# Norms of the first segments from the transposed tokens, transfers reordered, and low halves subtracted by GpSimd

### Which function is being tuned?

```python
def _rmsnorm(x, w):
    y = x32 * lax.rsqrt(jnp.mean(x32 * x32, axis=-1, keepdims=True) + RMS_EPS)
    return (y * w).astype(x.dtype)
...
h = _rmsnorm(x, norm1_w)
p = h @ w_in                      # split into r, k, v, xw, xa, xg and the convolution's parts
ps = _token_shift(ps, mu_shift)   # p + mu * (0.5 * (p[t-1] + p[t+1]) - p)
o_rwkv = _rwkv7_mixer(...)        # delta-rule scans over all tokens, forward and backward
x = x + concat([o_rwkv, o_conv]) @ w_out
x = x + _swiglu(_rmsnorm(x, norm2_w), ...)
return _rmsnorm(x, norm_f_w)
```

### What does the change do?

The norms of the first two segments, and those of the 16 edge tokens, are computed from the transposed tokens: ScalarE squares them, TensorE multiplies them with a matrix of ones and so has the sums of squares on all partitions at once, ScalarE takes the root and VectorE the reciprocal. The rows of these two segments are not loaded any more. The second segment's transposed tokens get a place of their own (in `KB`), so their transfers wait for nothing. The transfers are put in another order, and the rows of the later segments come in four pieces of 256 KB, between the pieces of the transposed tokens. The squares of rows are summed by 2 instructions for each segment and not by 4, at later slots. GpSimd subtracts the low halves for segments 1 to 7 (segment 0 stays with VectorE). The high halves of the four `r` weight tiles go from ScalarE to VectorE.

```diff
 # where things stand in the slots
-SCALE_AT, HIGH_AT, LOW_AT, SUM_AT = (0, 0, 1, 2, 3, 4, 7, 9), (1, 4, 7, 10), (2, 6, 9, 11), (1, 4, 4, 9)
+SCALE_AT, HIGH_AT, SUM_AT = (0, 0, 1, 2, 3, 4, 7, 9), (1, 4, 7, 10), (4, 10)
+def staged_part(n, q):
+    if n != 1:
+        return xs[:, part(q)]
+    pair = KB[q // 2]...
+def summed_at(n, c):
+    return SUM_AT[c] if n > 2 else 7 + 2 * c
 # transfers
-sp.dma_start(edge_r, d["x"][XT * P:XT * P + HALO, :])
-load_rows(0)
-ident, norm1_w, edge_x, load_x(0, 0), load_x(0, 1), w_in[0], load_x(0, 2), load_x(0, 3), chan, par, lora[0],
-w_in[1], w_in[2], load_rows(1), w_in[3], w_in[4], consts with the three masks,
-load_x(1, 0), w_in[5], ..., load_x(1, 3), w_in[8], lora[1], load_rows(2)
+load_x(0, 0), load_x(0, 1), edge_x, norm1_w, load_x(0, 2), load_x(0, 3), w_in[0], chan, par, w_in[1],
+load_x(1, 0) ... load_x(1, 3), w_in[2], lora[0], w_in[3], w_in[4], consts without masks, ident,
+w_in[5], w_in[6], load_rows(2, c, half) x4 (behind first_summed >= 2), w_in[7], w_in[8], lora[1],
+load_x(2, 0) ... load_x(2, 3), the three masks
...
 # GpSimd
-pool.wait_ge(wn_in, 32)
-edge_roots()
-roots(0)
 pool.wait_ge(edges_done, 1)
 place_edges(0)
 place_edges(1)
-roots(1)
-for n in range(2, NSEG):
-    roots(n)
-    place_edges(n)
+pool.wait_ge(idn_in, 16)
+for n in range(1, NSEG):
+    if n >= 2:
+        place_edges(n)
+    for q in range(4):
+        if q == 3 and n + 1 < NSEG:
+            roots(n + 1)
+        low_h(n, q)
+def low_h(n, q):
+    pool.wait_ge(h_hi_done, 4 * n + q + 1)
+    nc.gpsimd.tensor_tensor(inner(n, 1)[:, part(q), :], staged_part(n, q), inner(n, 0)[:, part(q), :],
+                            ALU.subtract).then_inc(h_lo_done, 1)
 # ScalarE
-act.wait_ge(edge_in, 32)
-nc.scalar.activation(edge_r, edge_r, ACT.Square, accum_out=edge_sum[0:HALO, :])
-squares(0, 0..3); high_h(0, 0); high_h(0, 1); split_w(0); high_h(0, 2); high_h(0, 3); split_w(1); squares(1, 0..3)
-split_w(2); split_w(3)
+first_squares(0, 0..3)
+nc.scalar.activation(edge_sq[:, :, :], edge_x[:, :, :], ACT.Square)
+first_roots(0); split_w(0); high_h(0, 0..3); split_w(1); first_squares(1, 0..3); split_w(2); first_roots(1)
+split_w(3)
+def first_squares(n, q):
+    nc.scalar.activation(squares_t[:, part(q), :], staged_part(n, q), ACT.Square).then_inc(first_squared, 1)
+def first_roots(n):
+    act.wait_ge(first_summed, n + 1)
+    nc.scalar.activation(spread_raw(n), first_sums(n), ACT.Sqrt, scale=1.0 / D, bias=eps[:, 0:1])
 # VectorE
+def spread_roots(n):
+    if n < 2:
+        dve.wait_ge(first_rooted, n + 1)
+        nc.vector.reciprocal(spread_raw(n), spread_raw(n)).then_inc(spread_left, 1)
...
-        for q in range(4):
-            if i == LOW_AT[q]:
-                low_h(n, q)
 # TensorE
+def first_spread(n):
+    for k in range(KT):
+        if k % KQ == 0:
+            pe.wait_ge(first_squared, 5 * n + k // KQ + 1)
+        ins = nc.tensor.matmul(first_sums(n)[:, 0:OWN], full[:, :], squares_t[:, k, :], start=k == 0, stop=k == KT - 1)
+    ...
 for slot in range(AHEAD):
     beside(slot, 0)
     beside(slot, 1)
     if slot == 0:
-        spread_roots(1)
+        first_spread(1)
```

More of the change, by code:

```diff
@@ L186, in phase_far @@
         pq = sc.ps("pq", (P, UN, C))
-        spread = sc.sb("spread", [P, OWN])
+        spread = sc.sb("spread", [P, OWN + HALO])
         xs = own_t[:, O_KD:O_KD + 2].rearrange("p n h t -> p (n h) t")
         xr = own_t[:, O_B:O_B + 2].rearrange("p n h t -> p n (h t)")
-        edge_r = rate[:, :, :].rearrange("p h t -> p (h t)")[0:HALO, :]
+        squares_t = own_t[:, O_B:O_B + 2].rearrange("p n h t -> p (n h) t")
         wn, full = sc.sb("wn", [P, KT]), sc.sb("full", [P, P])
-        sums, edge_sum, power = sc.sb("sums", [P, 2, 2]), sc.sb("edge_sum", [P, 1]), sc.sb("power", [P, 1])
+        sums, power, eps, warm = sc.sb("sums", [P, 2]), sc.sb("power", [P, 1]), sc.sb("eps", [P, 1]), sc.sb("warm", [P, 1])
         var, root, step = (sc.sb(n, [P, 2]) for n in ("var", "root", "step"))
[L196 to L202, removed]
+        diag = sc.sb("diag", [P, 2, P])
+        edge_x, edge_sq = sc.sb("edge_x", [P, KT, HALO]), sc.sb("edge_sq", [P, KT, HALO])
+        edges = sc.sb("edges", [P, 2, KT, HALO], F16)
+        xs_in, second_in = ([sc.sem(f"{n}{q}") for q in range(4)] for n in ("xs_in", "second_in"))
+        xr_in = [sc.sem(f"xr_in{c}") for c in range(2)]
+        edge_in, wn_in, idn_in, mask_in, squared, first_squared, first_summed, first_rooted, sums_read, rooted, pool_own = sc.sems(
+            "edge_in wn_in idn_in mask_in squared first_squared first_summed first_rooted sums_read rooted pool_own")
+        spread_left, scaled, h_hi_done, h_lo_done, edges_done, edged = sc.sems(
+            "spread_left scaled h_hi_done h_lo_done edges_done edged")
         const_in, par_in, lst_in, r_in, zeroed, dve_own, act_own = sc.sems("const_in par_in lst_in r_in zeroed dve_own act_own")
@@ L307, in load_w, with load_rows @@
                 sp.dma_start(wst[j % NF], d["w_in"][j]).then_inc(w_in[j % NF], 16)
[L309 to L313, removed]
+            def load_rows(n, c, half):
+                after(sp, squared, 2 * (n - 3) + c + 1)
+                if n == 2:
+                    sp.wait_ge(first_summed, 2)
+                row, at = n * OWN + c * P, slice(D // 2 * half, D // 2 * half + D // 2)
+                sp.dma_start(xr[:, c, at], d["x"][row:row + P, at]).then_inc(xr_in[c], 16)
             def load_x(n, q):
-                after(sp, h_lo_done, 4 * (n - 1) + q + 1)
-                sp.dma_start(xs[:, part(q), :], d["xT"][n][:, part(q), :]).then_inc(xs_in[q], 16)
+                if n >= 2:
+                    sp.wait_ge(h_lo_done, (0 if n == 2 else 4 * (n - 1)) + q + 1)
+                sp.dma_start(staged_part(n, q), d["xT"][n][:, part(q), :]).then_inc((second_in if n == 1 else xs_in)[q], 16)
             def load_lora(s):
@@ L331, in _, with load_first @@
-            for q in range(2, 4):
-                load_x(0, q)
+            def load_first(j):
+                sp.dma_start(wst[j], d["w_in"][j]).then_inc(w_in[j], 16)
+            load_x(0, 0)
+            load_x(0, 1)
+            sp.dma_start(whole(edge_x), d["edge_x"]).then_inc(edge_in, 16)
+            sp.dma_start(whole(wn), d["norm1_w"]).then_inc(wn_in, 16)
+            load_x(0, 2)
+            load_x(0, 3)
+            load_first(0)
             sp.dma_start(whole(chan), d["chan"]).then_inc(par_in, 16)
@@ L334, in _ @@
             sp.dma_start(whole(par), d["par"]).then_inc(par_in, 16)
+            load_first(1)
+            for q in range(4):
+                load_x(1, q)
+            load_first(2)
             sp.dma_start(whole(lst), d["lora"][0]).then_inc(lst_in, 16)
[L336 to L340, removed]
+            load_first(3)
@@ L341, in _ @@
+            load_first(4)
             for dst, src in consts:
                 sp.dma_start(whole(dst), d[src]).then_inc(const_in, 16)
+            sp.dma_start(whole(idn), d["ident"]).then_inc(idn_in, 16)
+            load_w(5)
+            load_w(6)
+            for c in range(2):
+                for half in range(2):
+                    load_rows(2, c, half)
+            load_w(7)
+            load_w(8)
+            load_lora(1)
             for q in range(4):
-                load_x(1, q)
@@ L345, in _ @@
-                load_w(NF + q)
-            load_lora(1)
-            load_rows(2)
+                load_x(2, q)
+            for dst, src in zip(b.masks, ("maskA", "maskL", "maskF")):
+                sp.dma_start(whole(dst), d[src]).then_inc(mask_in, 16)
             for s in range(2, NSET):
-                for q in range(4):
[L350 to L355, removed]
+                if s == NSET - 1:
+                    load_lora(s)
+                    break
+                if s > 2:
+                    load_x(s, 0)
+                    if s < FAR:
+                        load_rows(s + 1, 0, 0)
+                    load_x(s, 1)
+                    if s < FAR:
+                        load_rows(s + 1, 0, 1)
+                load_lora(s)
+                if s > 2:
+                    load_x(s, 2)
+                    if s < FAR:
+                        load_rows(s + 1, 1, 0)
+                    load_x(s, 3)
+                    if s < FAR:
+                        load_rows(s + 1, 1, 1)
+                else:
+                    for c in range(2):
+                        for half in range(2):
+                            load_rows(3, c, half)
@@ L373, in _ @@
             nc.gpsimd.memset(power[:, :], -0.5).then_inc(zeroed, 1)
+            nc.gpsimd.memset(eps[:, :], RMS_EPS).then_inc(zeroed, 1)
             pool.wait_ge(zeroed, N_ZERO)
             own = Chain(pool, pool_own)
[L377 to L393, removed]
-            def roots(n):
[L396 to L402, removed]
+            def roots(n):
+                pool.wait_ge(squared, 2 * (n - 2) + 2)
+                after(pool, rooted, 2 * (n - 2))
```

(88 more changed lines are left out.)

56 lines of the change are left out of this document (21 added, 35 removed).

### What did one profiled run look like?

The page is one execution under the profiler, slowest core; times in us unless marked ns, Lnnn a source line. Parts: engine busy times, 40 slices in busy tenths (PEclk is TensorE's granted clock), DMA queues, the critical chain, the costliest instruction groups (busy, mean ns, idle before and its releaser), DMA issues. The chain is left out here.

```text
span 920.7 us, 33124 instructions; the slowest of 8 cores (906.4 to 920.7 us)
## 1 busy us (share of the span) xinstructions
PE 801.7 (87%) x14770; PEld 640.9 (70%) x14770; DVE 619.5 (67%) x1032; ACT 565.5 (61%) x1077; POOL 36.2 (4%) x104
## 2 busy tenths in 40 slices
PE   0489779989989989999998758999887799999996
PEld 0367567877777878778786647888775377777774
DVE  2566658778878887888876656766453866665554
ACT  3378467878777888877877744446235654444442
POOL 3201010010100100100000000000000000000000
PEclk9789789999999999999999877999888989999999
DMA  8803020020210200100002203310204375555621
GB/s 237 268 27 92 14 82 15 14 83 14 44 54 18 80 27 14 38 3 15 3 4 94 70 8 101 95 70 4 94 3 155 144 274 206 206 206 206 206 93 46
DMA packets 22540, 78.87 MB, mean 86 GB/s; under 512 B 3280, under 2 KB 3792, under 8 KB 19584
## 3 DMA queue, kind: packets, MB, share of 16 engines
q1 hardware_dynamic: 22400, 76.76, 25.2%
HBM read 75.70 MB, written 1.05 MB: 83 GB/s over the span
## 5 line engine op out<-in xcount | busy, mean ns | idle before, releaser
L987 PE MATMUL far_proj<-all_hT,far_w_hi 128*128 128x258 f16 x1216 | 217.9, 280 | 17.3 <-ACT far_wa L427 8.0
L987 PE MATMUL far_proj<-all_hT,far_w_lo 128*128 128x258 f16 x608 | 169.4, 279 | 0.0
L427 ACT ACTIVATE far_GV<-far_pg 128x512 f16<-128x512 f32 x154 | 84.7, 600 | 87.7 <-PE far_pg L133 87.6
L987 PEld LDWEIGHTS far_proj<-all_hT,far_w_hi 128*128 128x128 f16 x1216 | 111.0, 100 | 37.0 <-ACT far_wa L427 8.3
L987 PEld LDWEIGHTS far_proj<-all_hT,far_w_lo 128*128 128x128 f16 x608 | 59.9, 99 | 12.9 <-issue 2.8
L884 DVE TENSOR_TENSOR far_X<-far_pg,scan_maskL 128x512 f16<-128x512 f32 x70 | 48.0, 686 | 26.8 <-PE far_pg L133 26.5
L1342 ACT ACTIVATE own_GV<-own_pg 128x512 f16<-128x512 f32 x44 | 24.1, 595 | 47.8 <-PE own_pg L133 47.8
L2204 ACT ACTIVATE ffn_sig<-ffn_g 128x256 f32<-128x256 f32 x22 | 8.4, 383 | 72.6 <-PE ffn_u L2268 72.6
L133 PEld LDWEIGHTS far_pg<-far_GV,far_Nh 64*64 64x64 f16 x1344 | 34.7, 110 | 22.7 <-issue 18.2
L133 PE MATMUL far_pg<-far_GV,far_Nh 64*64 64x64 f16 x1344 | 43.8, 196 | 5.1 <-ACT far_GV L427 4.5
L133 PE MATMUL far_pg<-far_X,far_GV 64*64 64x64 f16 x1120 | 31.3, 195 | 11.1 <-DVE far_X L884 8.5
(11 more groups left out here) (343 smaller groups left out, 2293.6 us busy)
## 6 DMA issues: line engine op xcount, KB each, us to landing
all_arrays<-w_in SPq DMA_DIRECT2D x23, 512.0 KB, 6.1
all_arrays<-x SPq DMA_DIRECT2D x16, 512.0 KB, 7.2
all_arrays<-xT SPq DMA_DIRECT2D x32, 256.0 KB, 3.4
all_ffn_st_gu<-w_gu SPq DMA_DIRECT2D x8, 1024.0 KB, 6.0
all_arrays<-w_gu SPq DMA_DIRECT2D x7, 1024.0 KB, 6.0
ffn_st_gu<-w_gu SPq DMA_DIRECT2D x7, 1024.0 KB, 6.0
all_ffn_st_d<-w_down SPq DMA_DIRECT2D x8, 512.0 KB, 6.6
all_arrays<-w_down SPq DMA_DIRECT2D x7, 512.0 KB, 7.4
```

The costliest lines, as they stand in the source:

```text
L427: nc.scalar.activation(dst, src, ACT.Copy, scale=scale).then_inc(sem, 1)
L987: ins = nc.tensor.matmul(proj[n % 2][:, 0:SEGW], w[:, place, k, :], hT[s % 2][:, h, k, :], start=(k == 0 and t == 0), stop=(k == KT - 1 an ...
```

### What were the times without the change?

| | before |
|---|---|
| time, median of 3 runs | 920.92 us (920.21 to 926.94) |
| the profiled execution: its own time, and its span | 922.48 us, 920.7 us |
| spans of the 8 cores | 906.4 to 920.7 us |
| mean granted TensorE clock of the slowest core | 0.950 |
| TensorE matmul busy | 801.7 us (87%) |
| VectorE busy | 619.5 us (67%) |
| ScalarE busy | 565.5 us (61%) |
| GpSimd busy | 36.2 us (4%) |
| moved by DMA | 78.87 MB |

### What was predicted before the run?

The start was taken as the bound, TensorE mostly waiting for 50 us and setting the pace afterwards. A 22 us shorter start, less 3 us, with 1 us from VectorE's subtractions, gave 20 us of gain: 901 us, range 892 to 911.

### Faster or slower?

New time over old: 1.0206, so slower.

| | before | after |
|---|---|---|
| time, median | 920.57 us (4 runs, 919.47 to 926.94) | 940.29 us (4 runs, 939.6 to 943.25) |
| the profiled execution: its own time, and its span | 922.48 us, 920.7 us | 943.25 us, 941.4 us |
| spans of the 8 cores | 906.4 to 920.7 us | 926.5 to 941.4 us |
| mean granted TensorE clock, slowest core | 0.950 | 0.935 |
| start to first scores, median of the cores | 91.1 us | 87.1 us |

The kernel became slower: the ratio of after to before is 1.0206, with a 95% interval of 1.0155 to 1.0257. "Scores" are the first group of matmuls of each scan step (line 1103 before, 1169 after), the first and last of which are used here as marks. The start gained 4 us, the scan lost 26, and the rest is what it was.

The account below looks back on a forecast made before the run.

Parts of the forecast that it names:

- the sum: Whole kernel: third tile 22 us earlier, 3 us taken off, 1 us for subtractions leaving VectorE; gain 20 us.
- Behind the start TensorE is full, so the shift should nearly all reach the end.: After the start: TensorE, 19.53 us busy of 20 between 60 and 80 us, passes nearly all 22 us to the end.
- A gain of 22 us in the start.: Start: fewer row transfers and GpSimd operations, no ScalarE wait; third tile starts near 28 us and not at 50.52.
- The roots of the first segment were to be done at 12 us: Start: transposed x in by about 8 us, then squares, sums and roots to 12 us.
- From the first tile to the third it was to take 11 us: Start: the first two tiles and the second sum take 11 us, after scaling and splitting to 17 us.
- its bounds of 3.2 and twice that: Start, on TensorE: each added sum of 8 matmuls takes 3.2 us, 0.394 us per matmul, up to double at low clock.
- Low halves on GpSimd: 1 us, mostly off the path.: Taking 28 subtractions of 0.69 us from VectorE is mostly off the path and gains 1 us.
- The strongest way to the other side, 941 us.: GpSimd's 5 us subtractions make TensorE wait 4 us at 7 segments, start only 8 us shorter: 941 us; slower by over 1%: 0.03.

### Why was the prediction wrong?

It forecast 901 us, 20 less than before; measured were 940.29 us, 20 more.

**The main cause of the slower time was not in the sum.** The change also puts the second of a segment's squares of rows one slot later on ScalarE, from slot 9 to slot 10. GpSimd's roots start when that square is done, and TensorE needs their diagonals at the end of slot 11. With the square in slot 9 the diagonals are ready 3.2 us before TensorE comes to them; in slot 10 the square also stands behind four activations of 2.08 us and begins 7.0 us later, and TensorE waits 4.2 to 5.1 us in each of five segments, 24.1 us in all, and then runs at a lower clock (0.50 to 0.72 granted over the next 5 us, and 1.00 at this place without the wait). With this one number put back the changed kernel took 903.6 to 906.0 us, a ratio of 0.983 to the kernel before; with this one number changed in the kernel before that took 958.2 us, a ratio of 1.040. The prediction priced what each engine had to do and not when it did it: the table of slots was in the diff, and the later square had no term in the sum.

**"Behind the start TensorE is full, so the shift should nearly all reach the end."** This is the step that failed. That TensorE is busy says that its inputs come in time now, not by how much; the slack was 3.2 us, less than one slot of 5.0 us. In place of no change behind the start the runs showed a scan 26 us longer (420.5 and not 394.4 us between first and last scores), and all of it is the square's: in slot 9 the same scan took 386.3 us.

**A gain of 22 us in the start.** The waits for transfers went, as forecast. But the median core reached the scan's first scores at 87.1 us and not 91.1, 4 us earlier. So the 905.83 us with the square in slot 9 lie near the forecast of 901 by luck: of the 15 us of gain some 3 come from the start, where 22 were forecast, 8 from the scan and 3 from the part behind it, where none were. Three sizes in the start were off:
- The roots of the first segment were to be done at 12 us and were at 17.2: the sums ended at 14.8, and a root of 0.49 and a reciprocal of 1.85 us followed. The reciprocal had no term at all.
- From the first tile to the third it was to take 11 us and took 19.5. The second sum took 5.40 us, inside its bounds of 3.2 and twice that, though 3.2 us is too low: the row's 0.394 us is the mean of an instruction, and the trace lists two for each such matmul, 0.54 us of busy time together, so 8 of them are 4.3 us at the full clock. Behind the sum came the splitting of weights, which kept VectorE's second reciprocal 4.9 us behind its root, then this reciprocal of 1.74 us and the scaling, for which ScalarE waited in the order of its program, and TensorE then for ScalarE, 6.41 us.
- The baseline was one core's. The third tile started at 50.52 us in the core shown, and at 44.0 to 50.5 over the eight, median 47.4; after it was 41.8. A start differs by core with its transfers, and the slowest core's is not the gain to be had.

**Low halves on GpSimd: 1 us, mostly off the path.** Right that it is off the path. A subtraction took 1.2 us there and 0.69 on VectorE, and the engine stood idle ahead of it; with the low halves back on VectorE the kernel took 939.16 us and not 940.29 with the square in slot 10, and 902.8 and 903.2 us and not 903.6 to 906.0 with it in slot 9. The 1 us of gain isn't to be seen.

**The strongest way to the other side, 941 us.** Its number is within a microsecond of the measured one by luck, as the runs refute its reason. It had GpSimd take 5 us for each subtraction and TensorE wait 4 us at 7 segments for them. The engine was right and so was the kind of wait; the subtraction took 1.2 us, and what came late was the diagonals, because of ScalarE. It had 3% beside 92% for faster, much too little for a schedule in which GpSimd's and ScalarE's work had been moved between slots.

**What was not foreseen and helped.** With the square in slot 9 the scan itself is 8 us shorter than before (386.3 against 394.4 us between first and last scores). In the core looked at step by step the whole of it lies in two steps, the first and the third, and in these two TensorE stood 2.3 and 3.9 us with nothing to wait for in the kernel before, and the granted clock was 0.64 to 0.67 there and for some microseconds behind. Of the 89 such stops of over 1 us in all traces 88 end 1.2 to 1.7 us behind a 16 KB packet of the queue that brings instructions. While rows came as two transfers of 512 KB in the kernel before, such packets were up to 13.6 us apart, where the median is 5.3. Loading the rows whole again, one behind the other, gave back 2 of the 8 us, with 9 stops of over 1 us on the eight cores, where the kernel before had 28 and the kernel with pieces 4. Why it gave back no more is open.

### What carries over to other kernels?

In a schedule of slots, look first for every entry of the table that moved, and for each follow the chain to its consumer: what the producer's engine does ahead of it in its new slot, how long the chain behind takes, and when the consumer comes for it; a move of one slot is free only if the slack is longer than a slot. A wait on the engine that sets the pace costs more than its length: here 4.6 us of waiting cost 7.1, the mean of five. And when a rearrangement disappoints, change single numbers of the schedule, in both kernels: here one number, worth 35 us, had hidden that all the rest together was 15 us faster.

### What did the runs show of the hardware?

- Waits of 3.7 to 5.1 us on TensorE (five in a core of the kernel after) were followed each time by a granted clock of 0.50 to 0.71 over 5 us, and the step grew by 6.0 to 8.2 us. In the kernel before a shorter stop, 3.9 us, had the same consequence (granted 0.64 and 0.67 in two stretches of 5 us, in and behind it).
- VectorE's reciprocal of 128x272 took 1.85 us, and of 128x256 1.74 us, where the multiply with two factors on the same 128x256 took 0.48: 3.6 times as long. ScalarE's root of the same tile took 0.48 us.
- A float32 sum of 8 matmuls of 256 columns took 5.40 us, the clock being at 1.2 GHz for the first part of it and at 2.4 GHz for the rest. The trace lists 16 instructions for it, two for each matmul, so the mean of 0.394 us that such a group of rows shows (128x256, 64 instructions, 17.4 us busy, in the kernel before) is not the price of a matmul: the 64 are 32 matmuls, 17.4 us / 32 = 0.54 us of busy time each. The Trainium skill, "FP8 and Floating Point Precision", section "TensorE Precision Notes", says that true FP32 takes 4 passes through the array; no run here shows the passes themselves.
- While rows came at 249 to 288 GB/s TensorE stood 3.9 and 1.8 us with nothing to wait for that the profile shows. The Trainium skill, "Runtime: NRT & Kernel Launch", section "Instruction fetch mechanics", says that each engine's instructions are fetched by DMA in blocks while it runs, mostly hidden. The trace agrees on the blocks (117 packets of 16 KB on the queue of kind "instruction" in the kernel before), and here they were not always hidden: of the 89 stops of over 1 us in the eight traces, with nothing else to wait for, 88 ended 1.2 to 1.7 us behind the end of such a packet. That the rows' traffic makes a packet late is argued from the times: up to 13.6 us between two packets amid the rows, where 5.3 us is the median.
- With nothing else changed but a square one slot later, one pair of cores of the kernel before had a mean clock of 0.91 to 0.92 in each execution (0.81 over most of the time from 105 to 240 us in the profiled one), and it was not the same pair each time. What brings this on is open.
